# The add of the expert output into x, moved from GpSimd to VectorE

**Profiler page.** The page is one execution under the profiler, slowest core; times in us unless marked ns, Lnnn a source line. Parts: engine busy times, 40 slices in busy tenths (PEclk is TensorE's granted clock), DMA queues, the critical chain, the costliest instruction groups (busy, mean ns, idle before and its releaser), DMA issues.

```text
span 2249.6 us, 30806 instructions
## 1 busy us (share of the span) xinstructions
PE 1935.2 (86%) x12198; PEld 1167.1 (52%) x12198; DVE 708.1 (31%) x1790; ACT 376.5 (17%) x837; POOL 42.7 (2%) x47
## 2 busy tenths in 40 slices
PE   4989988899999997599867998888884976899994
PEld 2437744666666553344434654445552754466652
DVE  1665535311111111761564211011112375422111
ACT  2124421000000000211431110000001122111111
POOL 0000000000000001200000000000001000000001
PEclk9999998899999998799988999999997998899997
DMA  8527503699999996722754899999996436379993
GB/s 270 196 75 244 206 1 124 253 427 427 427 425 428 427 425 265 292 75 75 269 217 162 358 426 428 427 425 429 426 426 218 177 127 247 153 299 424 423 422 127
DMA packets 135698, 656.36 MB, mean 292 GB/s; under 512 B 18632, under 2 KB 24239, under 8 KB 90062
## 3 DMA queue, kind: packets, MB, share of 16 engines
q1 hardware_dynamic: 115984, 621.43, 68.3%
q10 hardware_dynamic: 17342, 25.65, 3.2%
q0 software_dynamic: 2304, 8.39, 1.1%
HBM read 629.22 MB, written 26.21 MB: 291 GB/s over the span
## 4 chain that ended last, share of the span: by engine, by line
PE 59%; DMA 26%; DVE 10%; ACT 2%; issue 2%; POOL 1%; ACTq 0%; SPq 0%; POOLq 0%; DVEq 0%
DMA ring<-in_w_dram 21%; PE PS L990 10%; PE PS L806 8%; PE PS L1031 6%; PE PS L966 6%; PE PS L934 5%; PE PS L998 4%; PE PS L731 3%; DMA ring<-in_w_up_e_dram 3%; PE PS L865 3%; PE PS L835 2%; PE PS L1037 2%; PE PS L850 2%; PE PS L886 1%; PE PS L746 1%
## 5 line engine op out<-in xcount | busy, mean ns | idle before, releaser
L990 PE MATMUL PS<-ring,WK 128*64 128x256 f32 x3968 | 448.5, 381 | 37.3 <-DMA ring<-in_w_dram 34.5
L990 PEld LDWEIGHTS PS<-ring,WK 128*64 128x64 f32 x3968 | 276.6, 137 | 192.4 <-DMA ring<-in_w_dram 52.1
L1973 DVE TENSOR_TENSOR WK<-PS,WK 128x256 f32<-128x256 f32 x80 | 34.0, 424 | 802.7 <-PE PS L990 655.8
L966 PE MATMUL PS<-WK,QT 128*128 128x128 f32 x2048 | 248.7, 282 | 8.3 <-DVE WK L1936 8.3
L966 PEld LDWEIGHTS PS<-WK,QT 128*128 128x128 f32 x2048 | 239.6, 197 | 26.0 <-issue 17.3
L1031 PE MATMUL PS<-ring,WK 128*64 128x512 f32 x1008 | 230.9, 600 | 25.6 <-DMA ring<-in_w_dram 23.7
L806 PE MATMUL PS<-ring,HT 128*128 128x512 f32 x512 | 223.7, 592 | 0.0
L1231 ACT ACTIVATE V<-PS 128x512 f32<-128x512 f32 (+2 forms) x104 | 68.8, 662 | 848.3 <-PE PS L1031 642.2
L806 PEld LDWEIGHTS PS<-ring,HT 128*128 128x128 f32 x512 | 95.4, 190 | 111.0 <-issue 111.0
L1031 PEld LDWEIGHTS PS<-ring,WK 128*64 128x64 f32 x1008 | 71.4, 137 | 144.6 <-issue 135.9
L1962 DVE COPY WK<-PS 128x1024 f32<-128x1024 f32 x48 | 58.8, 1225 | 199.9 <-PE PS L966 199.9
(11 more groups left out here) (284 smaller groups left out, 1659.3 us busy)
## 6 DMA issues: line engine op xcount, KB each, us to landing
ring<-in_w_dram SPq DMA_DIRECT2D x187, 2048.0 KB, 23.8
ring<-in_w_mod_dram SPq DMA_DIRECT2D x48, 1024.0 KB, 7.4
ring<-in_w_gate_e_dram SPq DMA_DIRECT2D x30, 1024.0 KB, 14.4
ring<-in_w_up_e_dram SPq DMA_DIRECT2D x30, 1024.0 KB, 17.0
ring<-in_w_down_e_dram SPq DMA_DIRECT2D x30, 1024.0 KB, 17.6
ring<-in_w_ada_dram SPq DMA_DIRECT2D x24, 1024.0 KB, 7.3
ybuf<-V ACTq DMA_DIRECT2D x128, 128.0 KB, 7.5
ring<-in_w_in_c_dram SPq DMA_DIRECT2D x12, 1024.0 KB, 14.2
```

Source lines behind the costliest of these rows:

```text
L966: ins = pe.matmul(PS[:, B_T + k // 4, (k % 4) * P:(k % 4) * P + P], lhsT=Q4[:, t, k * P:(k + 1) * P], rhs=PICK[:, t, :], start=(t == 0), s ...
L990: ins = pe.matmul(PS[64 * h:64 * h + 64, B_H1 + g, 0:256], lhsT=XT[:, k, 64 * par:64 * par + 64], rhs=wv[:, k, 256 * h:256 * h + 256], sta ...
```

**Timings so far.**

- median of three runs: 2249.67 us
- the profiled execution: own time, span: 2251.38 us, 2249.6 us
- mean granted TensorE clock: 0.944
- busy: TensorE, VectorE, ScalarE, GpSimd: 86%, 31%, 17%, 2%
- chain that ended last: TensorE, DMA, VectorE, GpSimd: 59%, 26%, 10%, 1%
- of the chain: DMA of expert weights into the ring: 21%
- GpSimd adds (L706): 8, together 21.8 us, 2337 to 3390 ns each
- idle of ScalarE squares (L1256) until a GpSimd add: 13.3 us in 5 waits
- TensorE idle before the first transposes after layer one: 36.24 us, ended by VectorE's norm

**Reference program.**

```python
tokens = modulate(x, norm_ffn[l], sh2, sc2).reshape(-1, d)
f = hier_moe(tokens, w_group[l], b_group[l], w_expert[l], b_expert[l], w1[l], w3[l], w2[l])
x = x + gt2 * f.reshape(b, s_lat, d)
...
# inside hier_moe, at its end: y of each token's two experts, weighted and summed
y = y_rows[dest] * sw[:, None]
return jnp.zeros_like(h).at[stok].add(y)
```

**Patch.** The loop of GpSimd over the chunks, with its wait for `gated`, is gone. VectorE, which made the gated product, waits for its own instruction and adds the product to X itself. The add is the same, on the same float32 operands, and it signals `x_upd` as before. The semaphore `gated` is gone.

```diff
@@ class Moe, events
-   route=1, rb0=32, ..., weighted=c, gated=c, t_done=16, xt=16,
+   route=1, rb0=32, ..., weighted=c, t_done=16, xt=16,
@@ GpSimd, end of each layer
                 with pool.If(over < 1):
                     fetch(MAIN)
-                for c in range(mo.C):
-                    pool.wait_ge(sem(mo.s("gated")), mo.n("gated", c + 1))
-                    pool.tensor_tensor(X[:, c, :], X[:, c, :], fetched(c, 0), ALU.add).then_inc(sem("x_upd"), 1)
@@ VectorE, experts(mo), for each chunk c
                     dve.wait_ge(sem("dve_step"), w.next("dve_step"))
-                    dve.tensor_tensor(r0, r0, row_at(gate_row[c // 2]), ALU.mult).then_inc(sem(mo.s("gated")), 1)
+                    dve.tensor_tensor(r0, r0, row_at(gate_row[c // 2]), ALU.mult).then_inc(sem("dve_step"), 1)
+                    dve.wait_ge(sem("dve_step"), w.next("dve_step"))
+                    dve.tensor_tensor(X[:, c, :], X[:, c, :], r0, ALU.add).then_inc(sem("x_upd"), 1)
```

More of the change, by code:

```diff
@@ L288, in __init__ @@
                 self.events = dict(h_ready=2 * c, hT=2 * c, hT_out=2 * c, logits=1, oh=1, ranks=1, lx=1, le=1, picked=17, pick_step=34,
-                                   route=1, rb0=32, rb1=32, rb2=32 * (c == 4), rb3=32 * (c == 4), weighted=c, gated=c, t_done=16, xt=16,
+                                   route=1, rb0=32, rb1=32, rb2=32 * (c == 4), rb3=32 * (c == 4), weighted=c, t_done=16, xt=16,
                                    used=3 * self.steps, y_out0=16 * self.steps, y_out1=16 * self.steps)
```

**Predicted.** The chain gather, scale, combine, gate, add was taken to bound the time behind each expert layer. Gains of 3.4, 1.9 and 2.1 us, sum 7.4, less half a microsecond, gave 2242.8 us, 8 in 10 between 2238 and 2247.5.

**Effect.** About level: a run takes 0.23% less time than it did.

The changed kernel took 2244.53 us (median of 8 runs, 2242.94 to 2248.19) beside 2250.29 us for the kernel before (8 runs). The medians lie 5.8 us apart. The ratio, estimated over all these runs, is 0.9977, 95% interval 0.9967 to 0.9987: 5.2 us less, between 2.9 and 7.4. What follows goes by the ratio. The profiled execution has a span of 2242.7 us, granted clock 0.941.

What follows compares the result with a forecast made beforehand.

Steps and rivals of the forecast that it cites:

- the stretch behind an expert layer is bounded by gather, scale, combine, gate, add: Behind each expert layer no weight streams through TensorE; this chain bounds the time, and what it loses should reach the end.
- 3.4, 1.9 and 2.1 us in the three layers: Gains behind the first, second and third expert layers, with some 3.8 us per chunk after the change; sum 7.4 us.
- half a microsecond lost because GpSimd's mask memsets now run beside VectorE: After the first layer, GpSimd's mask memsets (1.5 us) run beside VectorE and may stall it; half a microsecond taken off.
- the weight stream moves with the norm: Weight transfers wait for ring slots that TensorE frees; otherwise only the last 2.1 us would stay, giving 2247.5 us.
- The rival of a slower kernel: VectorE's adds into X stretch to 3.25 us, a chunk costs 5.85 us, the whole 2258.6 us; chance of slower 0.04.

**Why the prediction was right, and what it mis-sized.**

**The main cause.** The add into x was done by GpSimd in 2.34 us, in series with VectorE's combine and gate; VectorE does it in 1.23 us. It was in series though two engines were at work, because GpSimd's add and VectorE's two-input operations do not run together: a VectorE row of 1.28 us took 3.24 beside it. A stretch here runs from a layer's first combine to the next norm's first transpose on TensorE, in the third layer to the end. With GpSimd doing eight useless adds beside the changed kernel, the three stretches grew by 16.4 us and the kernel fell from 5 us ahead of the kernel before to 10.1 us behind. With VectorE in the kernel before made to wait for every add, the stretches grew by only 2.05 us of 49.93. The change shortened the three stretches by 8.1 us: eight adds shorter by 1.11 us are 8.9, handovers between the engines and small differences 1.3, less the 2.05 us of overlap that the kernel before did have.

**Forecast: the stretch behind an expert layer is bounded by gather, scale, combine, gate, add, and what it loses reaches the end.** TensorE's idle time before the transposes behind the first layer fell from 36.24 to 31.94 us, so the bound was right; that all of it reaches the end is not borne out. Of the 8.1 us some 5 arrived. Sixteen VectorE operations added to the first or the second stretch of the changed kernel made the three stretches together 12.0 and 12.5 us longer than in the kernel before, and the kernel 11.0 (7.4 to 14.8) and 12.4 us (8.5 to 16.2) slower than it. But they were 20.1 and 20.6 us longer than in the changed kernel, and some 16 and 18 us of that arrived, each give or take 4.

**Forecast: 3.4, 1.9 and 2.1 us in the three layers, 7.4 in all.** Measured in the traces: 3.9, 2.0 and 2.2 us, 8.1 in all. The first was a little short, since a VectorE operation starts some 0.1 us before the row of the one before it ends where nothing ties them (a chunk every 3.72 us, not 3.8), and since GpSimd's memsets, now early, no longer lie beside the norm's first small operation (0.35 us in the kernel before, where a memset lay beside it, 0.17 now).

**Forecast: half a microsecond lost because GpSimd's mask memsets now run beside VectorE.** Wrong. Beside a memset of 0.54 us and four of 1.01 us together, gate and add took 1.23 us each, as alone. What stalls VectorE's two-input operations here is GpSimd's add, which reads SBUF; a memset does not.

**Forecast: the weight stream moves with the norm and gives nothing back.** No give-back can be seen: in the first trace of each kernel the three expert layers' matmuls span the same time to 0.4 us. In the second trace of the kernel before the second layer took 1.4 us more, so a smaller give-back could not be told from scatter.

**What was missed: the granted clock.** The forecast had no term for it. In three traces in which TensorE had idled 31.9 to 32.0 us behind the first expert layer (two of the changed kernel, one with VectorE work added in the second stretch), the second layer's attention, up to its first expert matmul, took 172.2 to 172.4 us; in two traces of the kernel before, with 36.1 to 36.2 us, 170.9 and 171.1. The last twenty matmuls of that attention ran at a granted clock of 0.50 (1.2 GHz) where they had run at 1.00 (2.4 GHz), 4.87 us busy against 2.68. About 1.3 of the 8.1 us go there. That the shift of the work in time sets it is a reading of eight traces; no run changed it alone, so it is argued and not shown.

**The sum.** Forecast 2242.8 us, measured 2244.53; forecast gain 6.9 us, measured 5.2 (2.9 to 7.4) and once more 4.7 (2.7 to 6.7). The 8.1 us less 1.3 are 6.8, in the first interval and just outside the second. That this is so near the forecast's 6.9 is luck: stretches taken 0.7 us too short and half a microsecond for memsets that cost nothing stand against 1.3 us lost to the clock, which the forecast did not have. Some 2 us between 6.8 and 5 stay open. They may be no more than scatter: in eight traces the time before the first stretch even begins was 891.8 to 898.2 us, and the third layer from its first transposes to its experts took 237.9 to 243.6 us; the two traces of the kernel before alone gave 237.9 and 239.8.

**The rival of a slower kernel** (VectorE's adds stretched to 3.25 us by something other than GpSimd's add, 2258.6 us) did not occur: all eight adds took 1.22 to 1.23 us. With useless GpSimd adds put beside them, eight VectorE rows took 3.2 to 3.4 us and the kernel 2258.7 us: the rival's price, but from the cause that it had left out.

**What to carry to other kernels.**

Before work is given to GpSimd "so that it overlaps", look in the timeline at VectorE's rows beside it: if a row is about as long as its own time plus what is left of GpSimd's, the two are in series, and the work belongs to whichever is faster; here that was VectorE, 1.23 against 2.34 us. A side add of GpSimd that nothing waits for is not free either: each cost VectorE 2.05 us here, while the memsets cost its gate and add nothing. And busy time can hide a wait: VectorE took eight adds more and was busy 708.0 us instead of 708.1.

**What the runs showed of the hardware that was not expected.**

- The three stretches' sum is fixed to 0.3 us between two traces of the kernel before and to 0.03 us between two of the changed kernel, while the medians scatter by several us. A change of 8 us in them is read far better from the trace than from times.
- Twenty matmuls behind the same waits of 1.28 and 2.97 us ran at a granted clock of 1.00 in one kernel and 0.50 in another, whose first stretch, some 240 us earlier, was 3.9 us shorter, and did so in every trace taken of these two. With the changed kernel's first stretch made 20 us longer, the second layer's attention up to its experts took 169.05 us, the shortest of all, where the changed kernel took 172.24.
- GpSimd's own add stretches too when VectorE holds it up: 3.31 us where it began 0.16 us into a combine, 2.34 alone.
